# Unread products on TensorE in the waits of the even layer's attention

### What is the reference?

```python
def mix_even(xn, past, lb, w_in, w_out, ...):
    hq, hf, hi, hgate, nq, kcr, vcr, ksr, vsr, kwr, vwr, ng = split_cols(xn @ w_in, EVEN_WIDTHS)
    ...                                                   # o_h: the recurrent part
    kc = rms_norm(nsa_compress(cmp_all[:, :, 0], cmp_pe[0], cmp_w1[0], cmp_w2[0]), qk_norm[1])
    vc = nsa_compress(cmp_all[:, :, 1], cmp_pe[1], cmp_w1[1], cmp_w2[1])
    o_c, o_s = nsa_cmp_sel(q, q_pos, kc, vc, slc_all[:, :, 0], slc_all[:, :, 1], rel_bias)
    o_w = window_attn(q, win_all[:, :, 0], win_all[:, :, 1], q_pos, k_pos_win, rel_bias)
    g = jax.nn.sigmoid(ng.astype(jnp.float32)).reshape(B, T, NSA_HEADS, 3)
    o_n = g[..., 0:1] * o_c + g[..., 1:2] * o_s + g[..., 2:3] * o_w
    out = jnp.concatenate([o_h, o_n.reshape(B, T, -1).astype(xn.dtype)], axis=-1) @ w_out
```

### What was edited?

A function `pe_unread` issues products of the identity with 512 columns of the residual stream into a PSUM bank from which nothing reads the result before it is overwritten. It is called at four places of TensorE's program; at the last, the two waits ahead of a sample turn's scores also change places.

```diff
+        def pe_unread(bank, n):
+            for _ in range(n):
+                nc.tensor.matmul(ps[:, bank, :], ident[:], h[:, 0:2, 0:256], start=True, stop=True)
+
         def pe_compress(pe):
...
+            pe_unread(7, 5)
             pe.wait_ge(cm_hid.sem, 2)
...
             last.then_inc(cm_ms.sem, 1)
+            pe_unread(7, 9)
...
             last.then_inc(sa_cpe.sem, 1)
+            pe_unread(0, 4)
             pe.wait_ge(sa_cdve.sem, QUERIES)
...
             def scores_w(b):
                 win = kv_buf[b % 3][:, WIN_AT:BUF]
-                pe.wait_ge(kv_loaded[b % 3].sem, 16 * NKV_LOADS * (b // 3 + 1))
                 if b:
                     pe.wait_ge(sa_rw.sem, b)
+                    pe_unread(2, 2)
+                pe.wait_ge(kv_loaded[b % 3].sem, 16 * NKV_LOADS * (b // 3 + 1))
```

### Where does the old version spend its time?

How to read it: one execution, slowest core, us unless ns; L and a number is a source line. 1 busy time by engine, 2 the same in 40 slices (tenths; PEclk the granted TensorE clock), 3 DMA queues, 4 the chain that set the end, 5 groups by cost and what they waited for, 6 DMA issues and landing times.

```text
span 1979.0 us, 27971 instructions
## 1 busy us (share of the span) xinstructions
PE 1819.0 (92%) x11210; PEld 1548.2 (78%) x11210; DVE 1059.4 (54%) x1513; ACT 545.0 (28%) x781; POOL 143.3 (7%) x135
## 2 busy tenths in 40 slices
PE   6999999999777798889999999999999867899998
PEld 6999976767566576446899997999997554899996
DVE  6776514546421643442677654777641753777652
ACT  5333210111101342221433322433320231433321
POOL 1000110000010110110100011110010000000010
PEclk9999999999567555689999999999999987999999
DMA  5445353221252400351666632677543614344431
GB/s 176 149 152 194 142 175 111 86 75 66 76 170 75 144 1 1 96 198 54 233 232 233 251 130 84 233 265 259 204 147 128 263 66 160 136 149 151 154 130 69
DMA packets 50797, 287.78 MB, mean 145 GB/s; under 512 B 8004, under 2 KB 21344, under 8 KB 26624
## 3 DMA queue, kind: packets, MB, share of 16 engines
q1 hardware_dynamic: 41840, 233.90, 33.2%
q0 software_dynamic: 4272, 46.53, 6.4%
q10 hardware_dynamic: 4608, 6.29, 1.0%
HBM read 280.51 MB, written 41.62 MB: 163 GB/s over the span
## 4 chain that ended last, share of the span: by engine, by line
PE 81%; DVE 9%; ACT 3%; DMA 3%; issue 2%; SPq 1%; POOL 0%; POOLq 0%; DVEq 0%; ACTq 0%
PE ps L687 14%; PE ps L688 14%; PE ps L689 14%; PE ps L699 6%; PE ps L1338 6%; PE ps L1387 4%; PE ps L2142 2%; DVE w_lo L678 2%; PE ps L1561 2%; PE ps L1687 2%; ACT w_hi L672 2%; PE ps L1271 2%; DVE mem L666 1%; PE ps L1703 1%; PE ps L1672 1%
## 5 line engine op out<-in xcount | busy, mean ns | idle before, releaser
L687 PE MATMUL ps<-x_hi,w_hi 128*128 128x320 f32 x1408 | 438.3, 311 | 29.8 <-DVE w_lo L678 23.1
L688 PE MATMUL ps<-x_lo,w_hi 128*128 128x320 f32 x1408 | 436.8, 310 | 0.0
L689 PE MATMUL ps<-x_hi,w_lo 128*128 128x320 f32 x1408 | 436.8, 310 | 0.0
L678 DVE TENSOR_TENSOR w_lo<-live,w_hi 128x2048 fp32r<-128x2048 f32 (+1 forms) x120 | 300.6, 2505 | 180.7 <-ACT w_hi L672 180.7
L672 ACT ACTIVATE w_hi<-mem 128x2048 fp32r<-128x2048 f32 (+1 forms) x120 | 250.3, 2086 | 259.4 <-DVE mem L666 259.4
L687 PEld LDWEIGHTS ps<-x_hi,w_hi 128*128 128x128 f32 x1408 | 265.8, 189 | 34.6 <-DVE w_lo L678 26.3
L688 PEld LDWEIGHTS ps<-x_lo,w_hi 128*128 128x128 f32 x1408 | 265.9, 189 | 0.0
L689 PEld LDWEIGHTS ps<-x_hi,w_lo 128*128 128x128 f32 x1408 | 265.9, 189 | 0.0
L687 PE MATMUL ps<-act_hi,w_hi 128*128 128x320 f32 x704 | 218.9, 311 | 6.5 <-DVE w_lo L678 6.5
L688 PE MATMUL ps<-act_lo,w_hi 128*128 128x320 f32 x704 | 218.2, 310 | 0.0
L689 PE MATMUL ps<-act_hi,w_lo 128*128 128x320 f32 x704 | 218.2, 310 | 0.0
(11 more groups left out here) (384 smaller groups left out, 2095.1 us busy)
## 6 DMA issues: line engine op xcount, KB each, us to landing
live<-in_w_fi SPq DMA_DIRECT2D x88, 1024.0 KB, 4.8
live<-in_w_fo SPq DMA_DIRECT2D x32, 1408.0 KB, 6.0
mem<-in_dil SPq DMA_DIRECT2D x16, 1152.0 KB, 11.6
out_old_dil<-in_old_dil POOLq DMA_DIRECT2D x8, 2032.0 KB, 9.0
live<-in_w_even SPq DMA_DIRECT2D x12, 1024.0 KB, 4.8
mem<-in_slc SPq DMA_DIRECT2D x48, 192.0 KB, 3.0
live<-in_w_gate SPq DMA_DIRECT2D x8, 1024.0 KB, 4.8
out_old_dil<-in_old_dil POOLq DMA_DIRECT2D x8, 1008.0 KB, 7.5
```

Source lines behind the costliest of these rows:

```text
L678: nc.vector.tensor_tensor(w_lo[:, slot, 0:w], ring[:, slot, 0:w], w_hi[:, slot, 0:w].bitcast(F32), ALU.subtract).then_inc(w_split.sem, 1)
L687: nc.tensor.matmul(out, wh, hi, start=first_k, stop=False)
L688: nc.tensor.matmul(out, wh, lo, start=False, stop=False)
L689: return nc.tensor.matmul(out, wl, hi, start=False, stop=last_k)
```

### What were the times without the change?

| | |
|---|---|
| time, median of 3 runs | 1971.54 us (1965.23 to 1979.38) |
| the profiled execution | 1980.99 us, span 1979.0 us |
| granted TensorE clock, mean | 0.903 |
| TensorE busy | 1819.0 us, 92% of the span |
| VectorE busy | 1059.4 us, 54% |
| ScalarE busy | 545.0 us, 28% |
| share of the chain of work that ended last | PE 81%, DVE 9%, ACT 3%, DMA 3% |

### What happened to the run time?

The edit saved 1.1% of the run time.

The changed kernel takes 1947.05 us (median, 1935.43 to 1951.58) against 1971.76 us before. That is 24.7 us less, where 68 us were forecast. Over all executions of both the ratio is estimated at 0.9892, 95% interval 0.9855 to 0.9929, which is a gain of 14 to 29 us. The profiled execution spans 1946.8 us at a mean granted clock of 0.926, against 1979.0 us at 0.903.

A forecast was written before the change was run, and what follows sets the result against it. The prediction took TensorE at half clock to bound the prompt attention. Savings of 45 us there, about 6 us ahead of it and about 17 us in the sample attention summed to 68 us, to 1904 us, range 1882 to 1955.

The forecast's parts named there:

- 6 us in the compression: Ahead of the prompt attention: the unread products there save about 6 us.
- 45 us in the prompt attention: Prompt attention, 24 turns: about 120 us at half clock becomes 75 us, 45 us saved.
- 17 us in the sample attention: Sample attention: its products save about 17 us, 3 us in each of four turns, the rest at its start.
- if the clock is held: Prompt attention: with the clock held, TensorE's products take about 2.6 us per turn, VectorE 2.2 us, a turn 3.1 us.
- two waits for VectorE of about 2 us: First turns of the prompt attention: TensorE waits for VectorE twice for about 2 us, where the clock may fall.
- weak point: First turns of the prompt attention: if the clock falls there it may stay at half, giving about 1950 us.
- the odd layer's attention: Odd layer's attention: busy 7.00 us of 10 at granted clock 1.00, taken to suggest that small products hold the clock.
- The 75 us: Prompt attention: 24 turns of 3.1 us each at full clock, 75 us in all.
- 12 were counted: Sample attention: 3 us saved in each of four turns that begin at half clock.
- The start, counted on for 5 us: Start of the sample attention: the rest of the 17 us saved, beyond the four turns' 3 us each.
- The case of products that run at half clock and overrun their waits: Overruns: 8 us ahead of prompt, 4 us ahead of sample, 2 us a turn; about 1996 us; slower has chance 0.08.
- 1.84 us a product: Added products: each costs 1.84 us if the clock falls despite them, against 0.96 us at full clock.

### Why the prediction had the sign right and the size wrong

**What was forecast.** TensorE ran the prompt attention (24 turns, 123 us) and parts of the sample attention at half clock, which it had lost in waits ahead of them; products that nobody reads, put into the waits, were to hold it. The sum was 6 us in the compression, 45 us in the prompt attention and 17 us in the sample attention, 68 us in all, to 1904 us. The kernel took 1947.05 us, 24.7 us less than before.

**The step that failed: "if the clock is held".** The 45 us of the prompt attention rested on it, and it was not held. The attention took 122.9 us, as before. In all three traces in which the unread products brought the clock to the attention at 1.00 and nothing more was added, it was 0.50 again by the end of the first two turns' scores: at about 637.9, 641.0 and 646.4 us, some 3 us behind the last unread product each time, when TensorE had waited about 1 us and worked 1.9 us on scores. From there it stayed at 0.50 to the attention's end, though the engine was busy for 20.00 of the 20 us from 680 to 700 us. The prediction had also misread this entrance: it counted two waits for VectorE of about 2 us, where the trace before shows one of 1.16 us for VectorE and one of 1.54 us for GpSimd.

**The main cause of the outcome** is therefore that the clock was lost again at the attention's entrance and that the attention's own products did not raise it in any trace, so that the stage stayed at 122.9 us. What was gained came from the sample attention (16.2 us) and the compression (4.5 us). Shown by an edit: with eight more unread products in the first four turns, the attention took 87.4 us in the profiled execution instead of 123, at 1.00 for 58 us without further help; the kernel's median fell to 1930.69 us. With those eight but without the 14 ahead of the attention it took 89.4 us in the profiled execution (median 1935.77 us). So the entrance decides, not the waits ahead of it. Which of the attention's products fail to raise the clock, the scores, the turning of the weights or the products with the values, was not taken apart. The prediction named the entrance as its weak point, with about 1950 us for it, but took it for the less likely case; the measured 1947.05 us lies in its range of 1882 to 1955 us by way of that weak point and not by its sum. What it had from the trace spoke only of holding: the odd layer's attention at 1.00 while busy for 7.00 of 10 us. For the entrance there was a row that said more: 120 us of nearly full occupation at 0.50 showed that here a clock once lost had not come back.

**Why the entrance is thin.** VectorE works for 3.35 us on a bias table before the first logits. Scores made at full clock are done sooner, so the next wait grew from 1.16 to 2.82 us. That wait came behind the fall; whether the clock would survive with the table made earlier was not tried.

**Full occupation did not bring the clock back.** The Trainium skill, page "TensorE: Matmul & The Clock Gate", section "What's actually happening", says that half rate is the default state and that activity releases it. The traces agree for products of 512 columns: behind three of them in the first turns the granted clock rose from 0.50 to 1.00. For the attention's small products they show less than that sentence suggests: 5.00 of 5.00 us busy, window after window, at 0.50.

**The size of a held clock.** A steady turn at full clock took 3.14 us (6.28 for two), as estimated from VectorE's 2.2 us and TensorE's 2.6 us. The 75 us worked out from it left out the first turns with their added products and the last turns, in which the clock fell again: 87.4 us, a gain of 35.6 us rather than 45. Over several executions the median gained less, 13 to 16 us over the changed kernel; the profiled execution was the shortest of four, and where the others lost it stays open. An estimate from the mean clocks, with 0.50 and 1.00 as the only levels: the profiled execution ran for 184 us at half clock (1915.7 us at 0.952), the others for 220 to 232 us (0.940 to 0.943). An attention at half clock to its end would have added over 100 us, so most of it was probably at full clock in the others as well.

**The terms that held.** The rest of the compression fell from 31.9 to 27.4 us (4.5, forecast 6); in the one trace without the sample's products it fell only to 29.9 us, as the clock fell earlier in that execution. The sample attention fell from 130.1 to 113.9 us (16.2, forecast 17): the turns no longer wait for their caches and, from the third sample on, follow each other every 10.6 us, where two turns had taken 25.6 us. With its products left out, and its two waits still exchanged, it took 131.0 us, so the gain is the products'. That the sum agrees is partly luck. The turns, from the second sample's scores on, gained 18.3 us (99.9 to 81.6) where 12 were counted. The start, counted on for 5 us, became 2.0 us longer: the four products ahead of its queries began at half clock, which the attention ahead had left, and took 6.64 us instead of 3.9 in a wait of 3.7 us. Taken apart, the products ahead of the prompt attention alone gave 7.0 us (1961.35 against 1968.32), those of the sample attention alone 17.3 us (1951.33 against 1968.67), and both 24.5 us (1944.15 against 1968.67), with wide intervals: under 1 to 17 us, 4 to 36 us and 15 to 31 us.

**Slower?** The case of products that run at half clock and overrun their waits, with about 1996 us for it, came about only at the start of the sample attention, where the four products overran theirs by about 3 us. Ahead of the prompt attention the first five ran at full clock in 4.45 us, and the nine, of which only the first began at half clock, ended 1.06 us before the scores. By the prediction's own 1.84 us a product that case would have overrun the waits of 5.5 and 9.5 us by 10.8 us and not by 8.

### What carries over to other kernels?

A clock that is kept through a wait is worth only what the work behind the wait can keep: look at the first microseconds behind the wait as closely as at the wait, and put the filler there too. Work that runs fully busy at half clock in the trace is a sign that it cannot raise the clock by itself, though it may well hold it once something else has raised it, as products of 512 columns did here. Where the granted clock differs between two traces ahead of the change, cut both into stages before a gain is put down to the change.

### What did the runs show of the hardware that was not expected?

- The same products held the clock but did not raise it: at 0.50 the attention stayed there to its end, busy for 91 to 100% of each window of 10 us from 660 us on; at 1.00 it stayed there for 58 us at 85 to 92% busy.
- At the attention's entrance the clock fell while TensorE was at work on scores or just at their end (637.9, 641.0 and 646.4 us in three traces), not deep in a wait. Elsewhere it fell in waits, of 2.19 us at 620.8 us in the kernel after, and of 1.54 us at 712.5 us in the kernel with products in the first turns.
- It differs between executions of the same code: the stage ahead of the change took 11.4 us more in one execution than in another, at 0.50 to 0.63 against 0.91 to 1.00 between 490 and 510 us.
